# The first three of six levels of a blocked triangular inverse move from TensorE to a row-by-row solve on VectorE

**Profile.** How to read it: one execution, slowest core, us unless ns; L and a number is a source line. 1 busy time by engine, 2 the same in 40 slices (tenths; PEclk the granted TensorE clock), 3 DMA queues, 4 the chain that set the end, 5 groups by cost and what they waited for, 6 DMA issues and landing times.

```text
span 1297.3 us, 26168 instructions
## 1 busy us (share of the span) xinstructions
PE 1276.9 (98%) x10502; PEld 1256.8 (97%) x10502; DVE 910.4 (70%) x1597; ACT 597.8 (46%) x835; POOL 45.0 (3%) x57
## 2 busy tenths in 40 slices
PE   6999999999999999999999999999999999999999
PEld 6999999999998999999999999999999989999999
DVE  6777656876668977775567775577766688777755
ACT  5444443543345554443444444455333555444443
POOL 1000001101000000000000001001010000000000
DMA  7454756413333645545545556544123335554554
GB/s 268 161 181 176 265 194 250 178 66 104 124 113 111 213 165 194 188 169 201 199 165 191 183 188 236 195 167 154 70 84 119 139 130 198 193 182 174 194 194 163
DMA packets 34052, 221.87 MB, mean 171 GB/s; under 512 B 4416, under 2 KB 5760, under 8 KB 8608
## 3 DMA queue, kind: packets, MB, share of 16 engines
q1 hardware_dynamic: 29088, 205.19, 45.1%
q10 hardware_dynamic: 4672, 13.45, 2.9%
q0 software_dynamic: 224, 2.28, 0.4%
HBM read 214.69 MB, written 8.49 MB: 172 GB/s over the span
## 4 chain that ended last, share of the span: by engine, by line
PE 90%; DVE 5%; ACT 2%; issue 1%; DMA 1%; POOL 0%; DVEq 0%; SPq 0%; ACTq 0%; POOLq 0%
PE bank L332 27%; PE bank L333 26%; PE bank L334 26%; DVE wlo L313 2%; PE bank L1083 1%; PE bank L1014 1%; PE bank L1102 1%; PE bank L1659 1%; DVE cv L851 1%; PE bank L926 1%; ACT whi L308 1%; PE bank L669 0%; DMA x<-xT 0%; PE bank L1569 0%; DMA raw<-stream 0%
## 5 line engine op out<-in xcount | busy, mean ns | idle before, releaser
L332 PE MATMUL bank<-xh,whi 128*128 128x264 f32 x2032 | 594.4, 293 | 10.6 <-DVE xl L2510 8.7
L333 PE MATMUL bank<-xl,whi 128*128 128x264 f32 x2032 | 576.9, 284 | 0.0
L334 PE MATMUL bank<-xh,wlo 128*128 128x264 f32 x2032 | 576.4, 284 | 0.0
L313 DVE TENSOR_TENSOR wlo<-raw,whi 128x2048 fp32r<-128x2048 f32 (+2 forms) x248 | 437.4, 1769 | 32.7 <-ACT whi L308 31.4
L332 PEld LDWEIGHTS bank<-xh,whi 128*128 128x128 f32 x2032 | 384.1, 189 | 15.8 <-DVE wlo L2503 8.7
L333 PEld LDWEIGHTS bank<-xl,whi 128*128 128x128 f32 x2032 | 384.4, 189 | 0.1
L334 PEld LDWEIGHTS bank<-xh,wlo 128*128 128x128 f32 x2032 | 382.0, 188 | 0.0
L308 ACT CAST whi<-raw 128x2048 fp32r<-128x2048 f32 (+1 forms) x191 | 354.9, 1859 | 29.9 <-PE bank L334 25.3
L332 PE MATMUL bank<-hh,whi 128*128 128x264 f32 x704 | 200.3, 285 | 0.0
L334 PE MATMUL bank<-hh,wlo 128*128 128x264 f32 x704 | 199.9, 284 | 0.0
L333 PE MATMUL bank<-hl,whi 128*128 128x264 f32 x704 | 198.7, 282 | 0.0
(11 more groups left out here) (396 smaller groups left out, 1373.5 us busy)
## 6 DMA issues: line engine op xcount, KB each, us to landing
raw<-stream SPq DMA_DIRECT2D x193, 1024.0 KB, 4.9
states<-states ACTq DMA_DIRECT2D x4, 1024.0 KB, 5.3
out_dns<-states ACTq DMA_DIRECT2D x8, 512.0 KB, 3.5
con<-consts ACTq DMA_DIRECT2D x1, 1057.0 KB, 4.8
raw<-stream SPq DMA_DIRECT2D x2, 512.0 KB, 6.5
kc<-kct ACTq DMA_DIRECT2D x2, 512.0 KB, 5.9
vc<-vct ACTq DMA_DIRECT2D x2, 512.0 KB, 8.0
out_ks<-kcache POOLq DMA_DIRECT2D x2, 508.0 KB, 4.0
```

The source lines that it names most:

```text
L313: return nc.vector.tensor_tensor(slot(wlo, r, lo, hi), slot(raw, r, lo, hi), slot(whi, r, lo, hi).bitcast(F32), ALU.subtract)
L332: nc.tensor.matmul(out, wh, mh, start=start, stop=False)
L333: nc.tensor.matmul(out, wh, ml, start=False, stop=False)
L334: return nc.tensor.matmul(out, wl, mh, start=False, stop=stop)
```

**Old kernel.**

| | before |
|---|---|
| median time | 1299.2 us |
| profiled execution: its time, its span | 1299.17 us, 1297.3 us |
| TensorE products busy, whole span | 1276.9 us (98%) |
| VectorE busy | 910.4 us (70%) |
| ScalarE busy | 597.8 us (46%) |
| chain of work that ended last | TensorE 90%, VectorE 5%, ScalarE 2% |
| 240 to 380 us (first layer): TensorE, VectorE, ScalarE busy | 138.46, 94.37, 59.19 us |
| 260 to 300 us of it: TensorE, VectorE, ScalarE busy | 38.91, 27.96, 17.61 us |
| granted TensorE clock there | 1.00 |

**Reference program.**

```python
def gdn_chunked(q, k, v, g, beta, S0):
    ...
    kk = jnp.einsum('bnhid,bnhjd->bnhij', kc, kc)
    A = jnp.where(j < i, bc[..., :, None] * kk * decay, 0.0)
    lhs = jnp.eye(C, dtype=A.dtype) + A
    rhs = jnp.concatenate([vc * bc[..., None], kc * (bc * jnp.exp(G))[..., None]], axis=-1)
    sol = lax.linalg.triangular_solve(lhs, rhs, left_side=True, lower=True, unit_diagonal=True)
    ...

def hybrid_layer(...):
    h = x + 0.5 * swiglu_ffn(rms_norm(x, lw['ffn1_norm']), lw['ffn1_w_gate_up'], lw['ffn1_w_down'])
    u = rms_norm(h, lw['mix_norm'])
    aq, ak, av, dn_raw, dn_z, dn_b, dn_a, gate_a, gate_d = split_in(u @ lw['w_in'])
    ...
```

**Modification.** The inverses of the diagonal blocks of 16 are computed by forward substitution on VectorE. The matrix A of a chunk goes to a scratch tensor in DRAM, its 32 diagonal blocks (4 heads, 8 blocks each) are loaded one to a partition, 15 rounds of a product and a subtraction solve all of them side by side, and the solved blocks go by another scratch tensor, whose other elements are zero, back into the layout that levels 4 to 6 use. These levels stay on TensorE; their slots move from 27 and 37 to 39 and 48, and some slots behind them by one or two. The core of the diff:

```diff
-K_M0 = K_SIN + N
-K_LEV = K_M0 + 128
-K_TRIL = K_LEV + 6 * 64
+LEV_FIRST, DB = 4, 16
+K_LEV = K_SIN + N
+K_TRIL = K_LEV + (7 - LEV_FIRST) * 64
...
+        dblk = nc.alloc_sbuf_tensor_at("dblk", [P, DB * DB], F32, offset=base0 + 4 * gbuf_at)
+        dinv = nc.alloc_sbuf_tensor_at("dinv", [P, DB * DB], F32, offset=base0 + 4 * (gbuf_at + DB * DB))
+        dtmp = nc.alloc_sbuf_tensor_at("dtmp", [P, DB * DB // 4], F32, offset=base0 + 4 * (gbuf_at + 2 * DB * DB))
+        a_dram = [nc.dram_tensor(f"a_dram{c}", (P, H * P), F32, kind="Internal").ap() for c in range(2)]
+        t_dram = [nc.dram_tensor(f"t_dram{c}", (P, H * P), F32, kind="Internal").ap() for c in range(2)]
...
-        def dve_U0(L, c):
-            VE.wait_ge(a_dn.sem, a_dn.at(L, "B", c))
-            VE.tensor_tensor(hd4(M[c]["U"][:, :]), hd4(M[c]["B"][:, :]), bcm(con[:, K_M0:K_M0 + P], 4),
-                             ALU.mult).then_inc(v_dn.sem, v_dn.mark("U00", c))
-            VE.wait_ge(v_dn.sem, v_dn.at(L, "U00", c))
-            VE.tensor_tensor(hd4(M[c]["U"][:, :]), bcm(ident, 4), hd4(M[c]["U"][:, :]),
-                             ALU.subtract).then_inc(v_dn.sem, v_dn.mark("U0", c))
-
-        def pe_T0(L, c):
-            TE.wait_ge(a_dn.sem, a_dn.at(L, "B", c))
-            pe_turn(L, c, lambda h: hs(M[c]["U"], h), CB[c][1], "T0", (v_dn, ("U0", c)))
-
-        def act_T0(L, c):
-            SE.wait_ge(pe_dn.sem, pe_dn.at(L, "T0", c))
-            SE.copy(M[c]["T"][:, :], CB[c][1][:, :]).then_inc(a_dn.sem, a_dn.mark("T0", c))
+        def blocks(t, c, h):
+
+            n = P // DB
+            return bass.AP(t[c].tensor, h * P, [[DB * H * P + DB, n], [H * P, DB], [1, DB]])
+
+        def act_zero_dram(L):
+
+            SE.wait_ge(ready0, 9)
+            for c in range(2):
+                SE.dma_start(t_dram[c].rearrange("p (r e) -> p r e", e=64),
+                             prod[:, :].unsqueeze(1).to_broadcast([P, H * P // 64, 64])).then_inc(d_zero, 16)
+
+        def act_A_out(L, c):
+            SE.wait_ge(v_dn.sem, v_dn.at(L, "A", c, 3))
+            SE.dma_start(a_dram[c], M[c]["Y"][:, :]).then_inc(d_aout.sem, 16)
+
+        def act_A_in(L, c):
+            SE.wait_ge(d_aout.sem, d_aout.at(L, 16 * c + 16))
+            if c:
+                SE.wait_ge(v_dn.sem, v_dn.at(L, "solved", 0))
+            for h in range(H):
+                SE.dma_start(dblk[8 * h:8 * h + 8, :].rearrange("p (i j) -> p i j", i=DB),
+                             blocks(a_dram, c, h)).then_inc(d_ain.sem, 16)
+
+        def dve_solve(L, c):
+
+            n = H * P // DB
+            a, t = [x[0:n, :].rearrange("p (i j) -> p i j", i=DB) for x in (dblk, dinv)]
+            if c:
+                VE.wait_ge(d_tout.sem, d_tout.at(L, 64))
+            VE.memset(dinv[0:n, :], 0.0).then_inc(v_dn.sem, v_dn.mark("zero", c))
+            VE.wait_ge(v_dn.sem, v_dn.at(L, "zero", c))
+            VE.memset(dinv[0:n, ::DB + 1], 1.0).then_inc(v_dn.sem, v_dn.mark("sub", c, -1))
+            VE.wait_ge(d_ain.sem, d_ain.at(L, 64 * c + 64))
+            for j in range(DB - 1):
+                m = DB - 1 - j
+                p = dtmp[0:n, 0:m * (j + 1)].rearrange("p (i k) -> p i k", i=m)
+                VE.wait_ge(v_dn.sem, v_dn.at(L, "sub", c, j - 1))
+                VE.tensor_tensor(p, bc(a[:, j + 1:DB, j], j + 1), bcm(t[:, j, 0:j + 1], m),
+                                 ALU.mult).then_inc(v_dn.sem, v_dn.mark("prod", c, j))
+                VE.wait_ge(v_dn.sem, v_dn.at(L, "prod", c, j))
+                name = ("sub", c, j) if j < DB - 2 else ("solved", c)
+                VE.tensor_tensor(t[:, j + 1:DB, 0:j + 1], t[:, j + 1:DB, 0:j + 1], p,
+                                 ALU.subtract).then_inc(v_dn.sem, v_dn.mark(*name))
+
+        def act_T_out(L, c):
+            if L == 0 and c == 0:
+                SE.wait_ge(d_zero, 32)
+            SE.wait_ge(v_dn.sem, v_dn.at(L, "solved", c))
+            for h in range(H):
+                SE.dma_start(blocks(t_dram, c, h), dinv[8 * h:8 * h + 8, :].rearrange("p (i j) -> p i j", i=DB)
+                             ).then_inc(d_tout.sem, 16)
+
+        def act_T_in(L, c):
+            SE.wait_ge(d_tout.sem, d_tout.at(L, 64 * c + 64))
+            SE.dma_start(M[c]["T"][:, :], t_dram[c]).then_inc(d_tin.sem, 16)
+
+        def pe_U0(L, c):
+            TE.wait_ge(d_tin.sem, d_tin.at(L, 16 * c + 16))
+            for h in range(H):
+                mm = TE.transpose(hs(CB[c][0], h), hs(M[c]["T"], h), ident)
+            mm.then_inc(pe_dn.sem, pe_dn.mark(f"U{LEV_FIRST - 1}", c))
...
         def pe_Y(L, c, lv):
-            if lv == 1:
-                TE.wait_ge(a_dn.sem, a_dn.at(L, "T0", c))
-            else:
-                TE.wait_ge(a_dn.sem, a_dn.at(L, "U", c, lv - 1))
+            TE.wait_ge(a_dn.sem, a_dn.at(L, "U", c, lv - 1))
...
-        LEV0, LEV1 = 27, 37
+        LEV0, LEV1 = 39, 48
...
             for c, s0 in ((0, LEV0), (1, LEV1)):
-                if s0 <= s < s0 + 17:
-                    (pe_Y, pe_Z, pe_U)[(s - s0) % 3](L, c, (s - s0) // 3 + 1)
+                if s == s0 - 1:
+                    pe_U0(L, c)
+                if s0 <= s < s0 + 8:
+                    (pe_Y, pe_Z, pe_U)[(s - s0) % 3](L, c, (s - s0) // 3 + LEV_FIRST)
...
-            if s == 54:
+            if s == 56:
                 pe_v_turn(L, 1)
-            if s == 56:
+            if s == 57:
                 pe_u0(L)
-            if s == 57:
+            if s == 58:
                 pe_S1(L)
-            if s == 58:
+            if s == 59:
                 pe_u1(L)
-            if s == 60:
+            if s == 61:
                 pe_o1(L)
...
         def dve_slot(L, s):
+            if s in (26, 36):
+                dve_solve(L, (26, 36).index(s))
...
             if s == 54:
-                dve_bV(L, 1)
                 dve_qk_sample(L)
                 dve_k_parts(L)
+            if s == 56:
+                dve_bV(L, 1)
...
+            for c, s0 in ((0, 22), (1, 32)):
+                if s == s0:
+                    act_A_out(L, c)
+                if s == s0 + 2:
+                    act_A_in(L, c)
+                if s == (30, 42)[c]:
+                    act_T_out(L, c)
+                if s == (32, 44)[c]:
+                    act_T_in(L, c)
...
-                    if i != 17:
-                        dve_levels(L, 2 * i)
+                    dve_levels(L, 2 * i)
...
-                if i == 16:
-                    dve_levels(L, 2 * i + 2)
...
+                    act_zero_dram(L)
```

More of the change, by code:

```diff
@@ L127, in host_constants @@
     c[:, K_SIN:K_SIN + N] = np.sin(ang)
-    c[:, K_M0:K_M0 + P] = (i[:, None] // 2 == i[None] // 2) & (i[:, None] < i[None])
-    for lv in range(1, 7):
+    for lv in range(LEV_FIRST, 7):
         s = 2 ** lv
         j = np.array([b * 2 * s + e for b in range(P // (2 * s)) for e in range(s)])
-        c[:, K_LEV + 64 * (lv - 1):K_LEV + 64 * lv] = (i[:, None] // (2 * s) == j[None] // (2 * s)) & (i[:, None] % (2 * s) >= s)
+        at = K_LEV + 64 * (lv - LEV_FIRST)
+        c[:, at:at + 64] = (i[:, None] // (2 * s) == j[None] // (2 * s)) & (i[:, None] % (2 * s) >= s)
     c[:, K_TRIL:K_TRIL + P] = i[:, None] >= i[None]
@@ L657, in build @@
         d_s2 = sig("d_s2", 16)
+        d_zero = ctx.enter_context(nc.semaphore("d_zero"))
+        d_aout, d_ain = sig("d_aout", 32), sig("d_ain", 128)
+        d_tout, d_tin = sig("d_tout", 128), sig("d_tin", 32)
         d_shift = ctx.enter_context(nc.semaphore("d_shift"))
@@ L1089, in dve_Y @@
             VE.tensor_tensor(hd4(M[c]["Y"][:, 0:256]), hd4(CB[c][0][:, 0:256]),
-                             bcm(con[:, K_LEV + 64 * (lv - 1):K_LEV + 64 * lv], 4),
+                             bcm(con[:, K_LEV + 64 * (lv - LEV_FIRST):K_LEV + 64 * (lv - LEV_FIRST) + 64], 4),
                              ALU.mult).then_inc(v_dn.sem, v_dn.mark("Y", c, lv))
@@ L1094, in pe_Z @@
             TE.wait_ge(v_dn.sem, v_dn.at(L, "Y", c, lv))
-            if lv > 1:
-                TE.wait_ge(a_dn.sem, a_dn.at(L, "U", c, lv - 1))
+            TE.wait_ge(a_dn.sem, a_dn.at(L, "U", c, lv - 1))
             for h in range(H):
@@ L1905, in pe_slot @@
                 pe_qk_product(L, 1)
-                pe_T0(L, 1)
             if s == 38:
@@ L1966, in pe_slot @@
                 pe_B(L, 0)
-            if s == 26:
-                pe_T0(L, 0)
             if s == 31:
@@ L1975, in dve_levels @@
             for c, s0 in ((0, LEV0), (1, LEV1)):
-                if s0 <= s < s0 + 18 and (s - s0) % 3 < 2:
-                    (dve_Y, dve_Z)[(s - s0) % 3](L, c, (s - s0) // 3 + 1)
+                if s0 <= s < s0 + 8 and (s - s0) % 3 < 2:
+                    (dve_Y, dve_Z)[(s - s0) % 3](L, c, (s - s0) // 3 + LEV_FIRST)
         def dve_slot(L, s):
+            if s in (26, 36):
+                dve_solve(L, (26, 36).index(s))
             if s == 5:
@@ L2075, in dve_slot @@
                 dve_q_rope(L, 1)
-                dve_U0(L, 1)
             if s == 38:
@@ L2092, in dve_slot @@
```

(8 more changed lines are left out.)

**Estimate beforehand.** The prediction took TensorE to bound the kernel, so work taken off it is gained while VectorE keeps up. From 1299.2 us it took off 26, added 8 for stops at the solves and 3 for the second chunk's end: 1284 us, range 1273 to 1295.

**Effect.** The kernel now needs 2.5% more time.

The changed kernel takes 1332.9 us (median of 4 runs, 1325.91 to 1336.72) against 1299.24 us for the kernel before: 1.0253 times as long, with a 95% interval of 1.0231 to 1.0274. It is slower by 34 us.

A forecast was written before the change was run, and what follows sets the result against it.

The forecast's parts named there:

- The work taken off TensorE: Levels 1 to 3 of the inverses: three Y, three Z, three transposes dropped, 6.5 us a chunk, 26 us in all.
- A solve's length: On VectorE: 30 dependent operations, 0.21 us apart, hold it for about 6.3 us in one piece.
- The stop behind a solve: In the combined projection: VectorE can be late by one tile, then stops TensorE; 2 us on each of four solves, 8 us.
- The end of the second chunk: Value transpose, its scaling and u0 now follow within two slots: 1 to 2 us a layer, 3 us in all.
- The way to the other side: At each solve: late 64-byte pieces of block transfers stop VectorE and TensorE about 8 us; 1308 us; chance of slower 0.09.

**Why the prediction was wrong.**

**The cause.** The kernel became 34 us slower because TensorE stood still at three places in each layer and then worked at half clock. The larger part of that comes from the solve, which holds VectorE for 7.35 us in one piece: with one of its 15 rounds in place of all, and every transfer kept, the kernel took 1304.0 us instead of 1332.9. The rest comes from moving the last steps of the delta rule by one or two slots, which made a stop of 1.26 us in each layer: with the one round and these slots put back, it took 1280.3 us. The bill of the changed kernel's profiled execution divides alike: 22.9 us of stops and 9.6 us of half clock behind the solves, 2.5 and 22.2 us at the stops of 1.26 us.

**The work taken off TensorE: right.** The prediction put it at 26 us. TensorE's busy time, less what half clock added to it, fell by 27 us (1276.9 to 1249.8). With both causes out, the kernel was 18.8 us faster than before, with 3.0 us of stops and 3.4 us of half clock still in its trace.

**A solve's length: nearly right.** Said: 6.3 us from operations 0.21 us apart. Measured: 7.35 us, since the operations on 48 to 64 elements a partition start 0.23 to 0.25 us apart and a clearing of the tile (0.5 us until the first product) comes first.

**The stop behind a solve: the first step that failed.** The prediction said that VectorE "can be late by one tile and then stops TensorE", and put 2 us on each of four solves, 8 us. Measured: 7.9 us and 3.5 us, 22.9 us in all. TensorE did not run out of banks first. In the middle of the next tile it needed an operand that ScalarE makes, and ScalarE stood 7.12 us for the tile that VectorE had not emptied; at the second solve it needed an operand that VectorE itself makes behind the solve. The slack was the distance to the next operand of any engine in the fixed order, not the number of banks. With the solve handed out in four parts over two tiles the stops became 2.8 and about 2 us.

**The clock: the second step that failed, missing from the sum.** The prediction counted a stop at its length and put nothing on what follows it. Each of these three stops was followed by products at a granted clock of 0.50 (1.2 GHz): 4, 5 and 20 us of them in the first layer, 33.5 us lost in the whole profiled execution, more than the 25.4 us of the three kinds of stops themselves. With the stops and the half clock as measured, the prediction's own sum gives 1299.2 - 26 + 25.4 + 33.5 = 1332 us, against 1336 us for this execution. That the 1.26 us of standing still brought the clock down, and not the products behind it alone, was shown by filling them with products that nobody reads: the next useful work came no earlier, the granted clock stayed at 1.00, and the kernel took 1319.9 us instead of 1332.9. The Trainium skill, "TensorE: Matmul & The Clock Gate", Part 1: The HAM clock gate, says that the throttled state is the default and that activity releases it, with two ratios only for this gate, half and full. The trace agrees: 0.50 and 1.00 are the only levels. The same page, in "HAM oscillation", describes a kernel that waits 3 to 5 us for a transfer between groups of products and pays for the return of the clock each time. Here a shorter wait, 1.26 us, had that price: 10 us for the stretch of 20 us.

**The end of the second chunk: the stop's length right by luck, its price wrong.** Said: 1 to 2 us a layer, between the value transpose and u0. Measured: a stop of 1.26 us a layer, but a few steps later, at the state update. With the half clock behind it, putting the slots back was worth 15 us beside the full solve and 24 us, by the medians, beside the one round. The clock decides the size: single executions with the one round lay 6 to 27 us above the same kernel with the slots put back.

**The way to the other side: right in direction, by another mechanism.** It named late block transfers and 1308 us. VectorE's first product began 0.1 us after the clearing of its tile, so it did not wait for the load. What DRAM cost is small: with both causes out and every transfer kept, 1280.3 us is 7 us above the 1273 us that the work taken off alone would give. The zeroing of the scratch is followed by 2.1 us of late weights; the six kernels of the experiments zero it too and have 0.2 to 1.1 us, and the zeroing was not tried by itself.

**Open.** Why the half clock lasts 4 us behind one stop and 20 us behind another was not settled. Both long stretches (383 to 404 us in the changed kernel, 304 to 324 us with the slots put back) hold products of two columns, but so does the short one from 305 to 313 us; with a clock that had not fallen, the same products ran at 1.00. Nor is it settled which stops bring the clock down. With one round, stops of 1.5 us behind the first solve were followed by a clock of 1.00 in both layers; with the solve in four parts, so was a stop of 2.0 us. And in each of these two traces the clock fell once, for some 4 us, with no stop of more than 0.55 us in the 10 us before.

**What to carry to other kernels.**

Where TensorE is 98% busy, work taken off it is gained only if no other engine gets a piece of work longer than the distance to the next operand that TensorE needs, through whatever queue that operand comes. Price a stop of TensorE at its length plus the half clock that may follow it; here the second part was the larger. Before moving a step by one slot, look what covered its latency: half a tile of weight products hid 1.2 us here, and at the end of the tile nothing did. Handing out the same solve in four parts and keeping the old slots of the last steps turned 34 us lost into 5 us gained.

**What the runs showed of the hardware that was not expected.**

A stop of 1.26 us, with TensorE busy before and after it, was followed by 20 us or more at a granted clock of 0.50, in both layers of the changed kernel. Stops of 1.1 us ahead of a product or a transpose, in the kernel before and in the changed one, were not. The clock did not fall at once: TensorE stood from 380.67 to 381.93 us and the windows show full clock until 383 us and half from 384 us on; behind the stop of 7.9 us, which began at 266.4 us, it fell at about 271.6 us, still inside it.

The kernel before repeats within 0.5 us, the changed one within 11 us, and the one with a single round within 21 us. In that last one the executions follow the mean granted clock, 1286.4 us at 0.999 and 1307.0 us at 0.980: the same program, with the same stops in its order of work, kept full clock in one execution and lost some 26 us to half clock in another.
